# A two-layer encoder on one core: the weight rests on VectorE, the experts by rank, a paired gather

## The edit

All 16 rests of `w_o` go from GpSimd to VectorE, as one 128 x 512 operation each: five before head 0, seven after head 7's probabilities, four before the residual. Each of the eight weighing steps now stands between a head's scaled maximum and its reciprocal. The top two experts come from a rank (how many experts are ahead of this one) instead of two rounds of maximum and comparison. The counting matmuls come before adaLN item 23 on TensorE. The first half of the gather does two feature tiles at a time in a new order of banks, with waits for the tokens' rests one by one.

```diff
@@ GpSimd
-                eng.wait_ge(k_zero, 1)
-                for j in range(2):
-                    w = wo_weights(j)
-                    for k in range(KD):
-                        eng.wait_ge(wo_high, KD * j + k + 1)
-                        for i in range(4):
-                            cut = slice(i * P, (i + 1) * P)
-                            ins = eng.tensor_tensor(wo_lo[j][:, k, cut], w[:, k, cut], wo_hi[j][:, k, cut].bitcast(F32), ALU.subtract)
-                        ins.then_inc(wo_low, 1)
@@ VectorE, attention
+                def wo_rest(j, start, end):
+                    for k in range(start, end):
+                        eng.wait_ge(wo_high, KD * j + k + 1)
+                        eng.tensor_tensor(wo_lo[j][:, k, :], wo_weights(j)[:, k, :], wo_hi[j][:, k, :].bitcast(F32), ALU.subtract)\
+                            .then_inc(wo_low, 1)
+
                 plain_job(11)
+                wo_rest(0, 0, 3)
                 plain_job(13)
+                wo_rest(0, 3, 5)
...
                         eng.tensor_scalar(rmax[:, hd % 2, :], rmax[:, hd % 2, :], -SCALE, None, ALU.mult).then_inc(max_ready, 1)
+                        weigh(21, hd, hd + 1)
                         eng.wait_ge(exp_ready, hd + 1)
...
                         ins.then_inc(probs_ready, 1)
-                        if hd < 4:
-                            weigh(21, hd, hd + 1)
-                        elif hd == HEADS - 1:
-                            weigh(21, 4)
+                        if hd == HEADS - 1:
+                            wo_rest(0, 5, KD)
+                            wo_rest(1, 0, 4)
...
+                wo_rest(1, 4, KD)
                 residual(64, WO_BANKS, proj_ready, lambda m: KD + m + 1, 0, 6)
@@ VectorE, router
-                best(logit, 0, one1)
-                link(eng.scalar_tensor_tensor(rest, one1, -3.0e38, logit, ALU.mult, ALU.add))
-                best(rest, 2, one2)
-                eng.tensor_tensor(taken, one1, one2, ALU.add).then_inc(taken_ready, 1)
-
-                eng.tensor_tensor(gates[:, 0, :], top[:, 2, :], top[:, 0, :], ALU.subtract).then_inc(gdiff_ready, 1)
-                take_columns(22)
+                eng.tensor_tensor(ahead[:, :, :, 0:E_N], rival, own_logit, ALU.is_gt)
+                link(eng.tensor_tensor(same, rival, own_logit, ALU.is_equal))
+                prior = prior_of.rearrange("p (a b) -> p a b", a=E_N).unsqueeze(1).to_broadcast(b_rank)
+                link(eng.tensor_tensor(ahead[:, :, :, E_N:2 * E_N], same, prior, ALU.mult))
+                link(eng.tensor_reduce(rank, ahead, AX.X, ALU.add))
+                eng.tensor_scalar(taken, rank, 2.0, None, ALU.is_lt).then_inc(taken_ready, 1)
+                eng.tensor_scalar(one1, rank, 0.0, None, ALU.is_equal)
+                link(eng.tensor_scalar(one2, rank, 1.0, None, ALU.is_equal))
+                link(eng.tensor_tensor(signed, one2, one1, ALU.subtract))
+                link(eng.tensor_tensor(signed, signed, logit, ALU.mult))
+                eng.tensor_reduce(gates[:, 0, :], signed, AX.X, ALU.add).then_inc(gdiff_ready, 1)
@@ ScalarE
+                eng.wait_ge(lo_ready, 4)
                 for a, b in HALVES:
-                    for k in range(KD):
-                        eng.wait_ge(hg_mm, KD * (a > 0) + k + 1)
+                    for n, k in enumerate(GATHER_ORDER):
+                        eng.wait_ge(hg_mm, KD * (a > 0) + n + 1)
@@ TensorE
                 ada(22)
-                ada(23)
-                ada_turn(22)
                 eng.wait_ge(taken_ready, 1)
...
+                ada(23)
+                ada_turn(22)
                 ada_turn(23)
-                eng.wait_ge(lo_ready, 4)
+                for k in range(0, KD, 2):
+                    for i in range(TT):
+                        gather(0, GATHER_ORDER[k], i)
+                        gather(0, GATHER_ORDER[k + 1], i)
+                for k in GATHER_ORDER:
+                    for i in range(TT):
+                        gather(1, k, i)
```

More of the change, by code:

```diff
@@ L75 @@
 N_KEEP = _cols(COLS, [("c", 8), ("ada_b", 96), ("g_mix", 16), ("g_ffn", 16), ("g_fin", 8), ("g_sgu", 4),
-                      ("d_skip", 4), ("g_q", 3), ("g_kv", 2), ("half_pi", 1), ("eps", 1), ("ident", P), ("step", 8), ("down", 8)])
+                      ("d_skip", 4), ("g_q", 3), ("g_kv", 2), ("half_pi", 1), ("eps", 1), ("ident", P), ("step", 8)])
 COLS_A = {}
@@ L85 @@
 N_D = _cols(COLS_D, [("router", 64), ("slot", UNITS * SUB), ("tri", P), ("unit", UNITS), ("chunk", F_CHUNKS), ("edge", 8), ("index", UNITS),
-                      ("half", 1)])
+                      ("half", 1), ("prior", 64)])
 def trunk(nc, x_in, keep_in, a_in, c_in, d_in, pre_in, moe_in, out, upto=4):
@@ L152, in trunk @@
         ph = Phase()
-        ph.at = 16560
+        ph.at = 16624
         row = ph.cut(2, P)
@@ L250, in trunk @@
         router = pd[:, 0:64].rearrange("p (k e) -> p k e", k=KD)
-        slot_no, tri, unit_no, chunk_no, edge, index, half_no = (
-            pd[:, COLS_D[n][0]:COLS_D[n][1]] for n in ("slot", "tri", "unit", "chunk", "edge", "index", "half"))
+        slot_no, tri, unit_no, chunk_no, edge, index, half_no, prior_of = (
+            pd[:, COLS_D[n][0]:COLS_D[n][1]] for n in ("slot", "tri", "unit", "chunk", "edge", "index", "half", "prior"))
         ph.at = UNITS * 512
@@ L260, in trunk @@
         rt = ph.cut(8, TT, E_N)
-        logit, is1, key, rest, one1, one2, taken, place = (rt[:, i] for i in range(8))
+        logit, rank, signed, _, one1, one2, taken, place = (rt[:, i] for i in range(8))
         both = rt[:, 4:6]
@@ L273, in trunk @@
         ends = ph.cut(E_N + 1)
-        top = ph.cut(4, TT)
+        ahead = h[:, 0, :].rearrange("p (a b c) -> p a b c", a=TT, b=E_N)
+        same = h[:, 1, 0:TT * E_N * E_N].rearrange("p (a b c) -> p a b c", a=TT, b=E_N)
         gates = ph.cut(5, TT)
@@ L360, in trunk @@
         ON_VECTOR = (10, 11, 18, 19, 20, 21)
-        LATE_BANK = {20: 5, 21: 5, 22: 0, 23: 5}
+        LATE_BANK = {20: 5, 21: 5, 22: 1, 23: 5}
+        GATHER_ORDER = (0, 2, 3, 4, 6, 7, 1, 5)
+        ROW_BANKS = (4, 6)
         TOKEN_BANKS = (2, 3, 6, 7)
@@ L912, in _ @@
                 for i in range(2):
-                    eng.activation(rows[:, 2 * i:2 * i + 2, :], bank[4 + i].rearrange("p (a b) -> p a b", a=2), ACT.Copy)\
+                    eng.activation(rows[:, 2 * i:2 * i + 2, :], bank[ROW_BANKS[i]].rearrange("p (a b) -> p a b", a=2), ACT.Copy)\
                         .then_inc(rows_act, 1)
@@ L1382, in _ @@
                 b3 = [P, TT, E_N]
-                down = kp("down").unsqueeze(1).to_broadcast(b3)
                 def wide(v):
@@ L1391, in _ @@
                 link(ins)
[L1393 to L1398, removed]
-                best(logit, 0, one1)
-                link(eng.scalar_tensor_tensor(rest, one1, -3.0e38, logit, ALU.mult, ALU.add))
-                best(rest, 2, one2)
-                eng.tensor_tensor(taken, one1, one2, ALU.add).then_inc(taken_ready, 1)
-                eng.tensor_tensor(gates[:, 0, :], top[:, 2, :], top[:, 0, :], ALU.subtract).then_inc(gdiff_ready, 1)
-                take_columns(22)
+                b_rank = [P, TT, E_N, E_N]
+                rival, own_logit = logit.unsqueeze(2).to_broadcast(b_rank), logit.unsqueeze(3).to_broadcast(b_rank)
+                eng.tensor_tensor(ahead[:, :, :, 0:E_N], rival, own_logit, ALU.is_gt)
[9 more added lines that the diff above has]
+                eng.tensor_reduce(gates[:, 0, :], signed, AX.X, ALU.add).then_inc(gdiff_ready, 1)
                 eng.wait_ge(taken_ready, 1)
@@ L1432, in _ @@
                     if a == 0:
+                        take_columns(22)
                         take_columns(23)
@@ L2106, in _, with gather @@
                 eng.matmul(bank[4][:, 48:56], ones[:, :], taken[:, 1, :], start=False, stop=True).then_inc(pos_mm, 1)
+                ada(23)
+                ada_turn(22)
                 ada_turn(23)
-                eng.wait_ge(lo_ready, 4)
[L2110 to L2121, removed]
-                        ins.then_inc(hg_mm, 1)
+                def gather(half, k, i):
+                    a, b = HALVES[half]
+                    if k == 0:
+                        eng.wait_ge(pick_ready, 2 * half + i + 1)
+                    if i == 0 and half:
+                        eng.wait_ge(hg_act, GATHER_ORDER.index(k) + 1)
+                    elif i == 0 and k in (0, 4):
+                        eng.wait_ge(lo_ready, 2 + k // 2)
+                    elif i == 0 and k == 1:
+                        eng.wait_ge(col_used, 24)
+                    for part in (tok_hi, tok_lo):
+                        ins = eng.matmul(bank[k][:, 0:(b - a) * SUB], part[:, i, k * P:(k + 1) * P], pick_r[:, i, a * SUB:b * SUB],
+                                         start=i == 0 and part is tok_hi, stop=i == TT - 1 and part is tok_lo)
+                    if i == TT - 1:
+                        ins.then_inc(hg_mm, 1)
@@ L2123, in _ @@
```

(8 more changed lines are left out.)

## What the kernel has to compute

```python
s = (q_nope . k_nope + q_rope . k_rope)          # 8 heads, 256 x 256 each
p = softmax(s * scale, axis=-1)
o = p @ v                                        # 8 heads x 128
x = x + g_m * (o @ w_o)                          # w_o: 1024 x 1024
h = rmsnorm(x, g) * (1 + sc_f) + sh_f
logits = h @ w_router                            # 8 experts
top_val, top_idx = lax.top_k(logits, 2)          # ties go to the lower index
gates = softmax(top_val)
y = sum over the two experts of gate * ((silu(h @ w1[e]) * (h @ w3[e])) @ w2[e])
x = x + g_f * y
```

## The kernel as it stood

| what | value |
|---|---|
| median of 3 runs | 1418.8 us (1418.34 to 1420.69) |
| the profiled execution, its span | 1418.57 us, 1416.8 us |
| busy: PE, DVE, ACT, POOL | 1306.9, 473.5, 334.8, 121.4 us |
| HBM read | 464.44 MB, mean 329 GB/s |
| one weighing step in a head (128 x 512, line 1025) | 0.75 us |
| VectorE waits for the exponential, each head | 1.09 us |
| the first matmul of an expert chunk (line 2146) | at 568.72 us |

### Its profile

One profiled execution on the slowest core, in us unless ns is written; L12 is line 12 of the kernel. 1 busy time (PEld: TensorE's weight loads), 2 busy tenths in 40 slices (PEclk: granted clock), 3 DMA queues, 4 the chain that ended last, 5 costly groups with the idle time before them and its releaser, 6 DMA issues.

```text
span 1416.8 us, 25619 instructions
## 1 busy us (share of the span) xinstructions
PE 1306.9 (92%) x9600; PEld 733.9 (52%) x9601; DVE 473.5 (33%) x879; ACT 334.8 (24%) x578; POOL 121.4 (9%) x195
## 2 busy tenths in 40 slices
PE   5989899999999798989999988998998998899897
PEld 4866789999988597322333322332332332233234
DVE  4996746555556635232221110110110011011015
ACT  4652243333331435110111110110110111011014
POOL 0152000000000522110000000000000000000000
PEclk8989999999999899999999999999999999999999
DMA  9543987442475218899999999999999999999990
GB/s 396 221 163 136 365 328 289 179 178 91 149 314 202 112 57 337 343 429 428 401 429 424 386 429 429 411 429 428 414 431 427 428 413 429 429 409 429 429 414 32
DMA packets 33551, 466.40 MB, mean 329 GB/s; under 512 B 3728, under 2 KB 3856, under 8 KB 4816
## 3 DMA queue, kind: packets, MB, share of 16 engines
q1 hardware_dynamic: 33264, 464.56, 79.0%
q0 software_dynamic: 224, 0.94, 0.2%
HBM read 464.44 MB, written 1.05 MB: 329 GB/s over the span
## 4 chain that ended last, share of the span: by engine, by line
PE 68%; DMA 18%; DVE 5%; issue 2%; ACT 1%; DVEq 0%; SPq 0%; POOL 0%; ACTq 0%
PE psum L2146 23%; DMA ring<-in_moe 18%; PE psum L2211 10%; PE psum L1875 9%; PE psum L1904 5%; PE psum L2160 3%; PE psum L1835 3%; PE psum L1967 2%; PE psum L2204 1%; PE psum L2120 1%; PE psum L2225 1%; PE psum L1941 1%; PE psum L1585 1%; PE psum L1625 1%; PE psum L1764 1%
## 5 line engine op out<-in xcount | busy, mean ns | idle before, releaser
L2146 PE MATMUL psum<-ring 128*64 128x512 f32 x2016 | 449.5, 595 | 32.7 <-DMA ring<-in_moe 26.7
L2146 PEld LDWEIGHTS psum<-ring 128*64 128x64 f32 x2016 | 139.0, 137 | 313.9 <-issue 313.6
L1500 DVE TENSOR_TENSOR arena<-arena,psum 128x256 f32<-128x256 f32 x77 | 32.4, 421 | 499.1 <-ACT arena L921 497.0
L921 ACT ACTIVATE arena<-psum 128x256 f32<-128x256 f32 x77 | 29.5, 383 | 537.1 <-PE psum L2146 424.8
L1506 DVE TENSOR_TENSOR arena<-arena,psum 128x512 f32 x77 | 53.0, 688 | 217.3 <-PE psum L2211 198.5
L567 POOL COPY ring<-arena 128x512 f32 x77 | 46.1, 616 | 755.7 <-PE psum L2146 640.8
L1239 DVE TENSOR_TENSOR ring_r<-ring,arena_r 128x1024 fp32r<-128x1024 f32 x72 | 84.1, 1221 | 53.2 <-ACT arena_r L795 53.1
L1875 PE MATMUL psum<-sq_r,arena_r 128*128 128x256 f32 x352 | 99.3, 282 | 1.6 <-PE psum L1904 1.6
L1875 PE MATMUL psum<-h_r,arena_r 128*128 128x256 f32 x352 | 98.8, 281 | 0.0
L1875 PE MATMUL psum<-sq_r,ring_r 128*128 128x256 f32 x352 | 98.6, 280 | 0.0
L795 ACT ACTIVATE arena_r<-ring 128x1024 fp32r<-128x1024 f32 x72 | 71.2, 1050 | 67.8 <-PE psum L1904 52.6
(11 more groups left out here) (373 smaller groups left out, 1569.4 us busy)
## 6 DMA issues: line engine op xcount, KB each, us to landing
ring<-in_moe SPq DMA_DIRECT2D x168, 2048.0 KB, 19.6
ring<-in_pre SPq DMA_DIRECT2D x48, 2048.0 KB, 11.4
ring<-in_pre SPq DMA_DIRECT2D x5, 1024.0 KB, 6.1
ring<-in_pre SPq DMA_DIRECT2D x1, 1536.0 KB, 11.7
arena<-in_pa SPq DMA_DIRECT2D x1, 1154.0 KB, 5.6
x<-in_x SPq DMA_DIRECT2D x1, 1024.0 KB, 7.6
out<-h SPq DMA_DIRECT2D x4, 256.0 KB, 2.8
ring<-in_pre SPq DMA_DIRECT2D x1, 768.0 KB, 7.5
```

Of the source, the lines that this page charges most:

```text
L921: eng.activation(by_tile(act_e[:, s, :]), up_part(side, s, 0), ACT.Silu).then_inc(e_silu, 1)
L1500: eng.tensor_tensor(by_tile(act_e[:, s, :]), by_tile(act_e[:, s, :]), up_part(side, s, 1), ALU.mult)\
L2146: ins = eng.matmul(bank[UP_BANK[side][s]][64 * j:64 * j + 64, :], hg_now[:, side, s, 4 * h + k, :], w[:, k, j, :], start=h == 0 and k == 0 ...
```

## Forecast, written ahead of the run

The expert weight stream sets the end and starts only after output projection and router, so savings ahead pass through: attention 7.2 us, router 1.2, gather 0.5, together 8.9 us, giving 1409.9 us, range 1406.0 to 1413.5.

## On the chip

New time over old: 0.9925, so faster.

| | before | after |
|---|---|---|
| median, 8 runs each | 1418.25 us | 1407.87 us |
| range | 1415.42 to 1424.72 us | 1404.75 to 1412.03 us |
| the profiled execution, its span | 1418.57 us, 1416.8 us | 1409.66 us, 1407.6 us |
| busy: DVE, POOL | 473.5, 121.4 us | 475.4, 93.0 us |

The ratio is 0.9925, 95% interval 0.9908 to 0.9941: 8.4 to 13.0 us are gone, 10.4 us by the medians; 8.9 us were forecast.

A forecast was written before the change was run, and what follows sets the result against it.

The forecast's parts named there:

- 5.5 us for the hold at head 0: Attention, head 0: VectorE's 5.71 us scaling of the maximum is held off by GpSimd's rests; moving them saves 5.5 us.
- 0.26 us in each of five later heads, 1.3 us: Attention, later heads: scaling beside GpSimd's work takes 0.43 us, 0.17 us without; about 0.26 us saved in each of five.
- 0.4 us for the moved weighing steps: Early heads: weighing steps (0.75 us) move into VectorE's 1.1 us wait for the exponential, taking 0.4 us off the chain.
- The sixteen rests on VectorE cost nothing: VectorE's added rests, about 0.7 us each: five before head 0, seven behind head 7, four before the residual; none counted.
- 1.2 us for the router: Router: fewer operations and earlier counting matmuls make 4.9 us about 3.1, less some waiting for GpSimd; 1.2 us gained.
- 0.5 us for gathering two tiles at a time: Gather: taking two tiles at a time hides about 0.5 us of the wait for the second pick.
- The gain passes to the end one for one: Expert weight stream, about 429 GB/s from slice 18: time taken off the chain ahead comes off the end in full.
- The slower case named in the prediction: Attention: the 5.71 us stay, seven rests behind head 7 (4.9 us) hold TensorE, router gain lost: some 1421 us; slower 0.03.

## Review

### Why the prediction was right

**The main cause.** In the kernel before, GpSimd made the rests of the output projection's weights in one run of 32 instructions, 13.2 us, that reached 6.4 us into the attention's first head. VectorE's scaling of two maxima per partition, 0.17 us when alone, took 5.71 us and ended 0.04 us after GpSimd's run. Every step of the attention waited behind it. The change takes that run away: the stretch from the first head's maximum to the last one's fell from 32.61 to 23.54 us, 9.07 of the 11.1 us that the changed stretches lost (10.4 us between the medians).

This is shown, not only argued. With the rests alone moved to VectorE that stretch took 25.18 us. With everything changed but the rests put back on GpSimd, the scaling took 5.75 us, the stretch 32.00 us, and the kernel about 8 us more than after. With the rests left on GpSimd but spread over the heads, the scaling took 0.17 us and the stretch 26.28 us: it was the overlap that cost, not where the rests were computed. And with the scaling written as two one-element instructions the hold passed over it (0.22 us) and fell on the next larger tensor_scalar (4.60 us), up to GpSimd's end again.

The Trainium skill, "SBUF — State Buffer", section "Who interferes with whom", has one pair of SBUF ports that VectorE and GpSimd share under an exclusive lock, and lists tensor_scalar, in its two-port mode, among what takes it. The trace agrees on who is held in the first head: tensor_scalars of 128x2 and 128x256 are, the row maximum out of PSUM (0.69 us within the run) and one-element scalings are not. That section has the lock go to one instruction at a time. GpSimd's instructions are 0.41 us each here and the hold spanned some 13 of them (5.71 us); here the measurement decides.

**Step by step.**
- *5.5 us for the hold at head 0*: 5.71 to 0.17 us. Right.
- *0.26 us in each of five later heads, 1.3 us*: the scalings there took 0.43 to 0.49 us and take 0.17 us. Four of the five lie between the two maxima and save 1.15 us there. The fifth, in the last head, saves nothing: TensorE has the projection to do meanwhile.
- *0.4 us for the moved weighing steps*: this is the term that was mis-sized. With the rests on VectorE, moving the steps shortened the stretch between the maxima from 25.18 to 23.52 us, 1.66 us: 1.17 us up to head 2's maximum (6.73 to 5.56 us), where steps of 0.48 and 0.75 us stood on the chain, and 0.49 us behind it.
- *A term that the forecast did not have, TensorE's clock*: up to head 2's maximum the kernel before took 13.01 us, of which 5.54 us are the hold. With the rests alone moved it took 6.73 us, so 0.74 us are left. In the kernel before the granted clock was 0.50 (1.2 GHz) between 476 and 484 us, behind TensorE's idle time; with the rests moved it was 1.00. Head 2's scores came late, and VectorE idled 0.79 us for them:

```profile
476.00:484.00 8.00, 5.64 (x18) 4.73 (x19) 4.74 (x13) 3.13 (x11) 2.35 (x5) 0.50 0.00 0
```

```profile
482.98 0.69 DVE L1345 TENSOR_REDUCE arena<-psum 128x2 f32<-128x512 f32 x1 [0.79 <-DVE ring L1025]
```

The four terms, 5.54, 1.15, 1.66 and 0.74 us, make 9.09 of the measured 9.07 us; the forecast had 7.2. The split between weighing and clock holds in this order only. With the rests still on GpSimd, moving the weighing gained 0.06 us up to head 2's maximum (13.01 to 12.95 us), for TensorE at half clock was what the heads waited for.
- *The sixteen rests on VectorE cost nothing*: right to 0.2 us for the whole change (last head's maximum to the logits 38.17 us against 38.01). It holds only because the last four weighing steps had left that place. With the rests moved and the weighing left where it was, the stretch was 39.93 us: rests and weighing together stood 7.2 us ahead of the low part that TensorE waited for. The two parts of the change need each other.
- *1.2 us for the router*: from the logits to the first gather matmul 9.32 us before and 7.99 us after, 1.33 us less. From logits to counts it is 4.88 to 3.26 us, forecast 3.1. Up to the mask of the chosen experts there are twelve operations before and five after; the forecast had thirteen and six. The first pick, now inside GpSimd's rests of the tokens, gave 0.3 us back, a wait for which the forecast had taken off 0.6 us.
- *0.5 us for gathering two tiles at a time*: the gather took 16.2 us instead of 17.0, but this is luck as far as the runs show. TensorE's granted clock was 0.50 for about 6.1 us of the old gather and 3.4 us of the new one. The old gather took 16.27 to 17.15 us in five profiled executions, with 4.6 to 6.5 us at 0.50; the new one took 14.6 us with none, in the kernel with the rests back on GpSimd. With half of the time at 0.50 taken off, an estimate, the old gather comes to 13.9 to 14.0 us each time and the new one to 14.5 and 14.6 us. So 2.7 us less at half clock would by themselves give 1.3 us, more than the whole 0.8 us, and no gain of the tile order is seen.
- *The gain passes to the end one for one*: first expert matmul to the end 848.08 and 847.61 us. Right here; with the same expert code, two of the variants had 849.4 and 850.1 us, so single executions keep it to within 2 us.

The slower case named in the prediction had two halves. The first, that the long scaling is no hold by GpSimd, fell with the runs above. The second, that the seven rests behind head 7 hold the last heads' low parts, came true only where the four weighing steps stood there too, at 1.9 us.

What stays open: the ranks, the order of the counting matmuls and the paired gather were not run by themselves. It is also open why the hold outlasts single GpSimd instructions at head 0. Inside GpSimd's similar run in the router, VectorE's tensor_scalars of 128x512 got through after 0.3 us, between two instructions, those of 128x16 took 0.16, 0.17 and 0.47 us, and one of 128x8 that reads every second element took 0.18 us. So the shape alone does not decide.

### What to carry to other kernels

A tiny instruction with a duration many times its usual one, ending where another engine's run ends, is a wait that no semaphore shows: compare its longest with its shortest time, and look up what the other engine did. Before moving GpSimd's elementwise work elsewhere, see when it runs; pacing it so that no long run lies over a latency-bound chain of VectorE gave 6.3 of the attention's 9.07 us here, with nothing moved to another engine. Fill the waits that an engine has anyway (here the 1.1 us for the exponential) and keep the places just ahead of a signal clear: the same 3 us of weighing steps cost 1.8 us behind the last head and nothing inside the heads.

### What the runs showed of the hardware

- VectorE's tensor_scalar on 128x2 elements waited 5.71 us through some 13 back-to-back GpSimd instructions of 0.41 us; in the later heads it took 0.43 to 0.49 us and ended with GpSimd's group of four, in whose last instruction it had begun. Inside GpSimd's run a reciprocal of 128x2 was not held (0.17 us), nor were two tensor_scalars of one element (0.22 us together).
- GpSimd is slowed as well: a group of four GpSimd instructions takes 1.70 us alone and 1.98 us beside one weighing step, and 3.34 us beside four of them.
- TensorE's clock carries a stall on. In the kernel before its granted clock fell to 0.50 at about 474 us, within the 6 us with little work, and stayed there until 484 us, 8 us beyond the end of the hold; in the gather, behind 3.88 us of waiting, it was 0.50 for 6 us. The new gather took 14.6 us in the profile in which the clock stayed at 1.00, and 16.2 us in the one in which it was 0.50 for 3.4 us.
- Of two executions, one can reach the same point of untouched code 2 to 5 us later (head 0's maximum began between 467.41 and 472.32 us over the profiles of seven kernels). Differences of 2 us are better read from stretches of the trace than from totals.
